# Four more buffers for the sample states, and a later request for x of tiles 1 and 2

### What does this kernel compute?

```python
# S_t = diag(exp(g_t)) S_{t-1} + k_t^T v_t ;  o_t = q_t S_t
# state_gla: (N_GLA, DEC_BATCH=128, heads 4, dk 128, dv 256) f32, 16 sequences a core
def gla_mixer(x, s0, w_in, w_gate_up, b_gate, norm_g, w_o):
    proj = x @ w_in
    q, k, v, r, gl = jnp.split(proj, ...)
    o, s = gla_core(q, k, v, g, s0)
    o = o * lax.rsqrt(jnp.mean(jnp.square(o), axis=-1, keepdims=True) + RMS_EPS) * norm_g
    return (o.reshape(bsz, t, GLA_DV) * jax.nn.silu(r)) @ w_o, s
...
x = layer_norm(ALPHA * x + h, ln1_g[i], ln1_b[i])
x = layer_norm(ALPHA * x + mlp(x, mlp_w_up[i], mlp_w_down[i]), ln2_g[i], ln2_b[i])
```

### What was edited?

States 8 to 11 get four buffers of their own in the place of tile 1 of `xf` (XF + 16384), and are requested right behind the last block of the recurrence, ahead of x of tile 0. States 12 to 15 use the buffers of states 4 to 7 again, each behind the store of the state that had it. x of tile 1 is requested behind the store of state 13, once the stores of states 8 to 11 have landed, x of tile 2 behind the store of state 14. GpSimd asks for `wo` behind its product for state 6 in place of state 8.

```diff
     S0 = ([at("S0_%d" % i, (128, 4, 256), F32, RING + 49152 + 4096 * i) for i in range(4)]
-          + [at("S0_%d" % (4 + i), (128, 4, 256), F32, RING + 4096 * i) for i in range(4)])
+          + [at("S0_%d" % (4 + i), (128, 4, 256), F32, RING + 4096 * i) for i in range(4)]
+          + [at("S0_%d" % (8 + i), (128, 4, 256), F32, XF + 16384 + 4096 * i) for i in range(4)])
...
-    s0buf = lambda s: s if s < 4 else 4 + s % 4
+    s0buf = lambda s: s if s < 12 else s - 8
...
-    s_S0 = [sig("s_S0_%d" % i) for i in range(8)]
-    s_gsd = [sig("s_gsd%d" % i) for i in range(8)]
+    s_S0 = [sig("s_S0_%d" % i) for i in range(12)]
+    s_gsd = [sig("s_gsd%d" % i) for i in range(12)]
...
-            if s == 8:
+            if s == 6:
                 for b in range(4):
                     pool.wait_ge(*s_gsd[b].got(b))
                 load("wo")
...
         sp.wait_ge(*s_on.got(15, 1))
+        for s in range(8, 12):
+            load_s0(s)
         load_x(0)
-        load_x(1)
         for s in range(NSEQ):
             b = s0buf(s)
             sp.wait_ge(*s_Sn.got(s, 3))
             sp.dma_start(out=gs[s].rearrange("h d v -> d h v"), in_=S0[b][:, :, :]).then_inc(*s_gsd[b].tick(s, by=16))
-            if s == 2:
+            if 6 <= s < 10:
+                sp.wait_ge(*s_gsd[s0buf(s - 2)].got(s - 2))
+                load_s0(s + 6)
+            if s == 13:
+                for j in range(8, 12):
+                    sp.wait_ge(*s_gsd[s0buf(j)].got(j))
+                load_x(1)
+            if s == 14:
                 sp.wait_ge(*s_gpd.got())
                 load_x(2)
-            if s >= 5 and s + 3 < NSEQ:
-                sp.wait_ge(*s_gsd[s0buf(s - 1)].got(s - 1))
-                load_s0(s + 3)
...
-        for s in (0, 1, 2, 3, 12, 13, 14, 15):
+        for s in (0, 1, 2, 3, 8, 9, 10, 11, 12, 13, 14, 15):
             sp.wait_ge(*s_gsd[s0buf(s)].got(s))
```

### What did one profiled run look like?

The page is one execution under the profiler, slowest core; times in us unless marked ns, Lnnn a source line. Parts: engine busy times, 40 slices in busy tenths (PEclk is TensorE's granted clock), DMA queues, the critical chain, the costliest instruction groups (busy, mean ns, idle before and its releaser), DMA issues.

```text
span 1662.0 us, 25718 instructions; the slowest of 8 cores (1657.2 to 1662.0 us)
## 1 busy us (share of the span) xinstructions
PE 1547.0 (93%) x8562; PEld 733.8 (44%) x8718; DVE 872.1 (52%) x1358; ACT 572.2 (34%) x940; POOL 259.6 (16%) x266
## 2 busy tenths in 40 slices
PE   5999988699999999999999899998999999999993
PEld 1444544244444444444444345444444444444441
DVE  2556555348844343443458755668644443433387
ACT  2465682036620310301346322246511301202365
POOL 2100102223000000000065000176000000000262
PEclk9999999799999999999999999999999999999997
DMA  9233017967330331133031100090232033000013
GB/s 143 52 77 52 16 37 233 220 160 117 52 51 1 51 51 29 23 51 51 1 51 24 28 1 5 4 147 11 47 51 37 15 51 51 1 1 1 1 76 135
DMA packets 48673, 91.75 MB, mean 55 GB/s; under 512 B 2960, under 2 KB 22544, under 8 KB 46496
## 3 DMA queue, kind: packets, MB, share of 16 engines
q0 software_dynamic: 27760, 54.69, 21.4%
q1 hardware_dynamic: 20784, 35.40, 6.6%
HBM read 127.07 MB, written 17.70 MB: 87 GB/s over the span
## 4 chain that ended last, share of the span: by engine, by line
PE 79%; DVE 8%; issue 5%; DMA 3%; ACT 3%; DVEq 1%; POOL 0%; SPq 0%; ACTq 0%; POOLq 0%
PE pb L512 62%; PE pb L366 3%; DVE xf L989 3%; PE pb L427 2%; PE pb L356 2%; PE pb L517 2%; DVE xf L999 2%; PE pb L469 1%; DMA S<-sg 1%; PE pb L563 1%; PE pb L565 1%; DMA scf<-cst 1%; DMA gs<-S 1%; PE pb L376 1%; PE pb L283 1%
## 5 line engine op out<-in xcount | busy, mean ns | idle before, releaser
L512 PE MATMUL pb<-xb,ring 128*128 128x512 bf16 x2755 | 607.1, 379 | 7.8 <-DVE hq L1063 4.5
L512 PE MATMUL pb<-hq,ring 128*128 128x512 bf16 x2496 | 569.8, 380 | 3.5 <-issue 0.2
L512 PEld LDWEIGHTS pb<-xb,ring 128*128 128x128 bf16 x2816 | 273.9, 98 | 336.5 <-issue 9.9
L512 PEld LDWEIGHTS pb<-hq,ring 128*128 128x128 bf16 x2560 | 250.2, 98 | 299.7 <-issue 2.1
L746 ACT ACTIVATE sqt<-pb 128x512 f32<-128x512 f32 x264 | 156.9, 595 | 606.4 <-PE pb L512 593.2
L1016 DVE SCALAR_TENSOR_TENSOR hq<-pb,sqt 128x512 bf16<-128x512 f32 x264 | 182.2, 691 | 254.0 <-ACT sqt L746 254.0
L1030 DVE TENSOR_TENSOR xf<-xf,pb 128x512 f32<-128x512 f32 x198 | 136.2, 688 | 168.8 <-PE pb L512 161.5
L1157 POOL TENSOR_SCALAR xb<-xf,prx 128x512 bf16<-128x512 f32 x96 | 151.8, 1582 | 299.9 <-DVE xf L1030 276.8
L1034 DVE SCALAR_TENSOR_TENSOR xf<-xf,prx,pb 128x512 f32<-128x512 f32 x96 | 71.7, 747 | 75.3 <-PE pb L512 75.1
L762 ACT ACTIVATE zsq<-xf,prx 128x512 bf16<-128x512 f32 x96 | 69.1, 720 | 91.5 <-DVE xf L1030 60.6
L999 DVE TENSOR_TENSOR xf<-xf,rst 128x512 f32<-128x512 f32 x128 | 96.4, 755 | 0.0
(11 more groups left out here) (173 smaller groups left out, 1080.2 us busy)
## 6 DMA issues: line engine op xcount, KB each, us to landing
ring<-mlp_w_up POOLq DMA_DIRECT2D x8, 2048.0 KB, 17.8
ring<-mlp_w_down POOLq DMA_DIRECT2D x8, 2048.0 KB, 16.5
S<-sg SPq DMA_DIRECT2D x16, 512.0 KB, 7.1
xf<-xt SPq DMA_DIRECT2D x4, 2048.0 KB, 13.9
gs<-S SPq DMA_DIRECT2D x16, 512.0 KB, 7.6
yt<-xf SPq DMA_DIRECT2D x8, 1024.0 KB, 4.0
ring<-conv_w_in POOLq DMA_DIRECT2D x3, 2048.0 KB, 16.8
xb<-xt POOLq DMA_DIRECT2D x4, 1024.0 KB, 11.6
```

Of the source, the lines that this page charges most:

```text
L512: ins = pe.matmul(pb[b][:, :], lhsT=wts(name)[:, c, m * 128:(m + 1) * 128], rhs=src[:, c, :], start=(c == 0), stop=(c == NCH - 1))
```

### How fast was the old version?

| | before |
|---|---|
| time, median of 3 runs | 1664.66 us (1664.5 to 1666.19) |
| profiled execution: time, span of its slowest core (core 0) | 1663.0 us, 1662.0 us |
| spans of the 8 cores | 1657.2 to 1662.0 us |
| PE busy, share of the span | 1547.0 us, 93% |
| mean granted clock of TensorE, core 0 | 0.983 |
| TensorE's waits for a state (L469) | 16.1 us in 2 waits, the longest 14.0 us |
| granted clock and DMA share from 262 to 290 us | 1.00, 1.00 at 313 GB/s |
| granted clock and DMA share from 290 to 310 us | 0.70, 0.93 at 171 GB/s |
| load of `wo` issued by GpSimd | 292.01 us |
| start of the `wo` groups (L512) | 347.26 us |

### What did the forecast say?

The prediction took TensorE to set the pace, its only long gap being for a transfer. From 1664.7 us it took off 19.7 for the wait and slow matmuls and added 1 for states 12 to 15: 1646 us, range 1642 to 1653.

### Faster or slower?

The kernel now needs 1.1% less time.

| | before | after |
|---|---|---|
| time, median of 5 runs | 1665.43 us (1664.5 to 1666.24) | 1648.96 us (lowest 1643.57) |
| ratio after to before, 95% interval | | 0.9886 (0.9851 to 0.9921) |
| profiled execution: span of its slowest core | 1662.0 us (core 0) | 1647.9 us (core 4) |
| spans of the 8 cores | 1657.2 to 1662.0 us | 1639.5 to 1647.9 us |
| first state's matmuls to first `wo` group, mean of 8 cores | 85.56 us (84.48 to 87.96) | 67.31 us (66.05 to 70.51) |

(One execution after the change, in which one die ran at a lower clock, took 1788.78 us; the ratios, here and in the experiments, leave out such executions.) The last row is read from each core's timeline of TensorE, from the first L469 (L470 after) to the first L512 (L513): it is the stretch that the change touches, and it became 18.25 us shorter in the mean.

What follows compares the result with a forecast made beforehand.

Steps and rivals of the forecast that it cites:

- The piece between the states and the first `wo` group loses 19.7 us: States 8 and 9 with their projection group on TensorE: 6.74 us in place of 26.41, saving 19.67 us.
- Late request, then slowed by the load of `wo`: State 8's load: requested at 292.91, half a microsecond before due, behind x; then wo's load keeps it 17.2 us.
- The rest moves up rigidly: Everything behind states 8 and 9: the whole 19.67 us lie on the path, so all later work starts earlier.
- 1 us charged for states 12 to 15 under the load of `wo`: Loads of states 12 to 15: landing from about 304, state 12 due at 308.7; thin margin, 1 us charged.
- wo goes out near 283: GpSimd's request for wo: out near 283, landing near 303 if its 20.1 us hold.
- x for tiles 1 and 2 is requested near 316 and 320 and comes in time: Loads of x behind the late stores: needed some 17 us a tile after 328, so no cost.
- The way to slower, in which state 12 waits as long as state 8 did: wo's load holds up state 12, giving back 19.7 us; x of tile 1 4 us late: 1669 us; slower 0.03.

### Why was the prediction right?

The forecast was 1646 us in a range of 1642 to 1653, from 1664.66; 1648.96 us were measured, a ratio of 0.9886 (0.9851 to 0.9921). The main cause of the gain: on the eight cores the requests for the sample states 8 to 11 began at 255.4 to 259.7 us, where state 8 had been requested at 288.5 to 292.9; so they had landed before TensorE needed them, near 293, and the wait of 14 to 20 us for them, with the slow matmuls behind it, fell away on every core.

- *The piece between the states and the first `wo` group loses 19.7 us, the waits and the matmuls that run 3.65 us in place of 1.94 behind them.* Right: from the first state to the first `wo` group the mean of the cores fell from 85.56 to 67.31 us, 18.25 us less, and with seven eighths of the weight load `wo` left out as well, when no core waited for a state, the piece took 66.51 us in the mean: 19.05 us less than before, against the 19.7 of the forecast. On core 0 before the change the granted clock fell while TensorE stood still, and it was 0.50, the lower of its two levels, while the 8 matmuls took 3.65 us; between 290 and 310 us it was 0.70 in the mean, and 1.00 with the change and seven eighths of `wo` left out. So a wait can cost more than its length: on core 0 the waits for states were 16.1 us and the piece 19.6 us longer than those 66.51.
- *Late request, then slowed by the load of `wo`.* Right, and the runs give the two their sizes. With x of tiles 1 and 2 moved back alone, in the old buffers, the kernel took 1661.21 us: state 8 came in time, but state 10 (on two cores state 9) then met the load of `wo` and was waited for 9 to 13 us. With only an eighth of `wo` loaded, and state 8 requested 1.6 us earlier in the mean, nearly as late as before, it took 1651.68 us. With both it took 1647.05 and 1647.65 us. In the piece, of which the change took off 18.25 us, the clear queue alone takes off 3.6, the smaller `wo` alone 13.0, and both together 17.3. So the gain of the buffers lies in the date of the request: 35 us early, a state is in before `wo` goes out.
- *The rest moves up rigidly.* Right as far as the runs can tell: 18.25 us less in this piece, 16.5 us less in the medians of the time, with an interval of some 13 to 25 us by the ratio.
- *1 us charged for states 12 to 15 under the load of `wo`.* Right in the mean, too small for the slowest core, which is what the metric takes: the piece averages 67.31 us where 66.51 us were measured with seven eighths of `wo` left out, a difference of 0.8 us; but on core 4 TensorE waited 3.66 us for state 13 and 0.70 us for GpSimd's product for state 7, and later 1.28 us for a cast that GpSimd ran late, behind its own wait of 4.50 us for the last states' stores. What was mis-sized is "wo goes out near 283", one time for all cores: it went out between 277.87 and 288.67 us, 284.4 in the mean. It was early on cores 2 and 7, which had asked for the states first (255.4 and 255.5 us) and moved 356 and 375 GB/s between 259 and 268 us, and latest on cores 4 and 5, which asked at 258.7 and 258.4 and moved 206 and 239 GB/s.
- *x for tiles 1 and 2 is requested near 316 and 320 and comes in time.* The request for tile 1 went out at 314.8 to 322.5 us on seven cores and at 328.4 on core 4, that for tile 2 at 319.3 to 329.8. No core's TensorE waited for x itself by the profile.
- *The way to slower, in which state 12 waits as long as state 8 did.* It did not come; the longest wait for a state in the profiled execution was 3.66 us. The change as a whole is needed for that margin: with x of tile 2 back behind the store of state 2 the kernel took 1652.43 us, through a path that the forecast had not named, GpSimd standing up to 14.86 us at the issue of `wo` while its next product was due. Where `wo` stands in GpSimd's program, behind state 6 or state 8, made no difference to the time that the runs can show (1648.48 us behind state 8).

The order in which the forecast put the two causes was the weak part: it called the late request the cause and the load of `wo` an addition. By the runs neither alone makes the whole wait, and the load of `wo` is the heavier one.

### What carries over to other kernels?

When TensorE waits for a transfer that was requested half a microsecond before it was due, look at what else is on the DMA engines while it is under way: here a 512 KB load took 5.8 us where only an eighth of a weight was being loaded, and 17 to 18 us beside the whole weight (2 MB in SBUF). A buffer of its own pays by letting the request go out before the big transfer; moving the other transfers out of its own queue, alone, moved the wait to the next request that met the big transfer (1661.21 us, a quarter of the gain). Charge a margin on the slowest of the cores, not on the one whose rows are at hand.

### What did the runs show of the hardware?

- Two queues on the same DMA engines share unevenly in effect: with 2 MB of `wo` in flight the states' loads took 17.2 us before the change (core 0) and 18.4 us after it (core 4), with 256 KB of it 5.8 us. Between 292 and 300 us of the kernel before, core 0, GpSimd's queue with `wo` had 66.1% of the engines' time and moved 0.70 MB, SyncE's queue 14.3% and 0.30 MB. The engines were about as busy with `wo` under way as without it, but moved fewer bytes by the profile's count: 171 GB/s at a busy share of 0.93 between 290 and 310 us, 313 GB/s at 1.00 between 262 and 290. That count has `wo` at 2 MB, as it stands in SBUF in bf16; in memory it is 4 MB of f32. The Trainium skill, page DMA: Bandwidth & Descriptors, section "Queues, rings and completion order", says that each DMA engine goes round the queues that have work, a packet at a time. The trace agrees that both make progress, but no run here shows the turns themselves, nor whether they are what makes a state's load slow.
- The cores' rates differ widely in one and the same stretch. Between 259 and 268 us of the changed kernel two of the cores show (the line above each row names its columns):

```profile
core 0: us, PE busy (x) PEld busy (x) DVE busy (x) ACT busy (x) POOL busy (x), PEclk, DMA share, GB/s
259.00:268.00 9.00, 8.84 (x39) 4.00 (x39) 3.97 (x9) 1.88 (x2) 3.23 (x2) 0.91 0.79 186
...
core 7: us, PE busy (x) PEld busy (x) DVE busy (x) ACT busy (x) POOL busy (x), PEclk, DMA share, GB/s
259.00:268.00 9.00, 9.00 (x45) 4.52 (x44) 5.09 (x11) 1.75 (x3) 3.11 (x2) 0.98 1.09 375
```

  Part of this is the start: core 7 asked at 255.5 us and core 0 at 259.0, and between 268 and 277 us it was core 0 that moved 346 GB/s and core 7 296. The Trainium skill, page HBM Reference, section "Specifications (TRN2)", says that two cores share a memory domain. No run here shows which cores those are or that this is the reason; with `wo` behind state 8 it was core 0 that moved 308 GB/s in that stretch, and core 2, at 356 in the changed kernel, 211.
- What a wait costs in the matmuls behind it does not follow from its length alone. A state's 8 matmuls take 1.94 us as a rule; they took 3.65 us behind 14.01 us of idle time before the change (core 0), 3.59 us behind 2.37 us on core 2 of the kernel before with x of tiles 1 and 2 late and an eighth of `wo`, and 1.91 us behind 3.66 us on core 4 of the changed kernel. The granted clock while these matmuls ran was 0.50, 0.53 and 1.00: the lower of its two levels, close to it in the mean, and the upper.
